# Hybrid encoder block on one Trainium2 core: the rows of two expert blocks gathered by one indirect transfer of 128 partitions and transposed together

## The chip, the cores and the metric

The kernel runs on 1 core of one Trainium2 chip. The metric is the device time of the core in microseconds. Before the change it is 1101.68 us, the median of 3 runs.

## The reference, cut to what matters

One pre-norm encoder layer for 512 tokens of width 1024, all in float32: a mixer (differential attention beside a gated linear recurrence), a residual, then a mixture of experts, a residual and a final norm. The change touches the experts alone. Each token is routed to 2 of 32 experts, and each expert is a gated MLP with its own three weight matrices (2 MB each).

```python
g_prob = softmax(xt @ w_gr + b_gr); p_top, g_top = top_k(g_prob, 1)          # one of 4 groups
e_prob = softmax(logits of the 8 experts of that group); top_k(e_prob, 2)     # two experts in it
for gi in range(N_GROUPS):
    a = einsum('nd,edf->nef', xt, w_gate[gi])      # D = 1024 -> F = 512
    u = einsum('nd,edf->nef', xt, w_up[gi])
    hid = silu(a) * u * combine[:, gi, :, None]
    y = y + einsum('nef,efd->nd', hid, w_down[gi]) # F = 512 -> D = 1024
```

## The kernel before, in words

The first 540 us are the mixer, its output projection and the router. The router builds a table of blocks: block `b` is expert `b` with up to `CAP = 64` of its tokens. An expert with more than 64 tokens gets a further block behind the 32 regular ones; here there is one, block 32, so that 33 blocks run. The columns of the table are `tab_token` (which row of the normed activations in DRAM belongs in each of the 64 places; an empty place holds an index out of bounds, which the transfer skips), `tab_pair` (where the result row goes) and `tab_weight`. Every column repeats its 64 places on partitions 64 to 127, so that a block's column can be read on either half. `TABW = MAXB + PREF` is the width of the table.

The loops are written by engine, each engine with its own program, with semaphores between them; there is no scheduler. Block `b = 2 t + p`: `t` counts pairs, `p` is 0 or 1 and picks the buffer.

- **SP** loads weights into `ring[0]` and `ring[1]`, which hold one expert each (`w_gate`, `w_up`, `w_down`); expert 2 has a buffer of its own (`extra_gate`, `extra_rest`). `refill(q, e, done)` loads the first halves of gate and up when PE is half through its gate and up products of the block that used the buffer (`gate_up_half`), the second halves when it is through (`gate_up`), and down when the down products are done (`down_done`). All are on one DMA queue (q1).
- **POOL** copies 64 token indices to `idx_g[:, p]` and gathers 64 rows of 4 KB from DRAM to `xg[p]` (L628, L630, queue q0), one transfer a block; the gather of block `b + 2` is issued just behind the scatter of block `b - 1`. It scatters each block's 64 result rows (`ysb[p]`) to DRAM (L646).
- **PE**, per block: 16 gate and up products (L1535; each shows as two matrix instructions), then `turn_rows(b + 1)`, the 8 transposes of the next block's rows `xg` (L1521), then 4 transposes of `hid` (L1543), then 8 down products (L1555).
- **ACT**: silu (L1233), `leave_xT` (the 8 transposes out of PSUM to `xT[1 - p]`, L1228), `hidT` (L1236), and half of the result (L1242).
- **DVE**: `hid` = up times weight times silu (L1024), and the other half of the result (L1029).

At the end SP loads the scattered rows back, and POOL, DVE and ACT sum, norm and store them.

Of the kernel before, what the change touches and what calls it, by code (L numbers as in the profile page):

```python
# [45 lines left out]
NG, NE, NX = 4, 8, 32  # L46
F = 512
NF = F // P
CAP = 64
MAXB = (2 * T - NX) // CAP + NX + 1  # L50
PREF = 2
TABW = MAXB + PREF
LEVELS = (64, 32, 16, 8, 4, 2)
NOPAIR = 1 << 20
# [83 lines left out]
def encoder_block(nc, a, out):  # L138
    const_at = small_constants()[1]
    scratch_h = nc.dram_tensor("normed_rows", [T, D], F32, kind="Internal").ap()  # L140
# [11 lines left out]
    with ctx:  # L152
# [47 lines left out]
        keep = region(128 * KB, end)  # L200
# [8 lines left out]
        tab_token = keep("tab_token", [TABW, 1], I32)  # L209
        tab_pair = keep("tab_pair", [TABW, 1], I32)  # L210
        tab_weight = keep("tab_weight", [TABW, 1])
        eid = keep("eid", [MAXB - NX + 1], I32)
        idx_g = keep("idx_g", [2, 1], I32)
        idx_s = keep("idx_s", [2, 1], I32)
        wslot = keep("wslot", [2, 1])
        done_flag = keep("done_flag", [8])
        shared = 128 * KB + sum(
            (4 * n + 31) // 32 * 32 for n in
            (sum(n for _, n in const_at.values()), 2 * P, D, D, NK + 2, 8, 64, NG + NX, TABW, TABW, TABW,
             MAXB - NX + 1, 2, 2, 2, 8))  # L220
        front2 = region(shared, end)
        catT = front2("catT", [2 * H, T])
        qe = front2("qe", [3, 8, P])
# [13 lines left out]
        route_at = region(shared + 32 * KB, end)  # L237
        x2 = region(shared + 16 * KB, shared + 32 * KB)("x2", [NT, D])
        moe = region(shared, shared + 32 * KB)
        xg = [moe(f"xg{p}", [D]) for p in range(2)]  # L240
        xT = [moe(f"xT{p}", [NK, CAP]) for p in range(2)]
# [19 lines left out]
        ps = ctx.enter_context(nc.psum_tensor("ps", [P, 8, 512], F32))  # L261
# [5 lines left out]
        ident, before, ones = cc("ident"), cc("before"), cc("ones")  # L267
# [7 lines left out]
        def sem(name):  # L275
            return ctx.enter_context(nc.semaphore(name))
# [15 lines left out]
        gathered = [sem(f"gathered{p}") for p in range(2)]  # L292
# [65 lines left out]
        ranked = sem("ranked")  # L358
# [7 lines left out]
        idx_ready = sem("idx_ready")  # L366
        sidx_ready = sem("sidx_ready")
        xT_ps = sem("xT_ps")
        xT_sb = sem("xT_sb")
# [49 lines left out]
        def _(sp):  # L419
# [86 lines left out]
            sp.dma_start(extra_rest[:, NK * F:], w_down[2]).then_inc(extra_in[2], 16)  # L506
            sp.wait_ge(routed, 1)

            for p in range(2):
                sp.wait_ge(gathered[p], 16)  # L510
            sp.dma_start(extra_rest[:, 0:NK * F], w_up[2]).then_inc(extra_in[1], 16)

            def refill(q, e, done):
# [35 lines left out]
        def _(pool):  # L549
# [73 lines left out]
            pool.wait_ge(tabled, 3)  # L623
            pool.wait_ge(rows_out, NT * 16)

            def gather(b, p):

                pool.tensor_copy(idx_g[0:CAP, p, :], tab_token[0:CAP, b, :]).then_inc(idx_ready, 1)  # L628
                wait_apart(pool, tabled, 3, (idx_ready, b + 1))
                pool.indirect_dma_start(xg[p][0:CAP, :], None, scratch_h,  # L630
                                        bass.IndirectOffsetOnAxis(ap=idx_g[0:CAP, p, :], axis=0), bounds_check=T - 1,
                                        oob_is_err=False).then_inc(gathered[p], 16)

            def scatter(t, p, first):

                b = 2 * t + p
                pool.wait_ge(xT_ps, b + 1)
                gather(b + PREF, p)
                if not first:

                    pool.wait_ge(scattered[p], 16 * t)
                pool.tensor_copy(idx_s[0:CAP, p, :], tab_pair[0:CAP, b, :]).then_inc(sidx_ready, 1)
                wait_apart(pool, tabled, 3, (sidx_ready, b + 1))
                pool.wait_ge(y_lo, b + 1)
# [5 lines left out]
            gather(0, 0)  # L650
            gather(1, 1)
            for p in range(2):
                scatter(0, p, True)
            with pool.Fori(1, NX // 2) as t:
# [32 lines left out]
        def _(dve):  # L687
# [328 lines left out]
            dve.tensor_copy(tab_weight[:, :, 0], ps[:, 4, 2 * TABW:3 * TABW]).then_inc(tabled, 1)  # L1016
            dve.wait_ge(tabled, 3)

            def expert(t, p, first):
                b = 2 * t + p  # L1020
                dve.tensor_copy(wslot[CAP:P, p, :], tab_weight[CAP:P, b, :]).then_inc(w_ready, 1)
                dve.wait_ge(w_ready, b + 1)
                dve.wait_ge(silu_done, b + 1)
                dve.scalar_tensor_tensor(hid[p][CAP:P, :], ps[CAP:P, 2 + p, :], wslot[CAP:P, p, :], sl[p][CAP:P, :],  # L1024
                                         ALU.mult, ALU.mult).then_inc(hid_done, 1)
                dve.wait_ge(down_done, b + 1)
                if not first:
                    dve.wait_ge(scattered[p], 16 * t)
                dve.tensor_copy(ysb[p][0:CAP, F:], ps[CAP:P, 6 + p, :]).then_inc(y_hi, 1)  # L1029

            for p in range(2):
                expert(0, p, True)
            with dve.Fori(1, NX // 2) as t:
# [22 lines left out]
        def _(act):  # L1056
# [169 lines left out]
            def leave_xT(b, p):  # L1226
                act.wait_ge(xT_ps, b + 1)
                act.activation(xT[p][:, :, :].rearrange("p k s -> p (k s)"), ps[:, p, :], ACT.Copy).then_inc(xT_sb, 1)  # L1228

            def expert(t, p, first):  # L1230
                b = 2 * t + p
                act.wait_ge(gate_up, b + 1)
                act.activation(sl[p][CAP:P, :], ps[0:CAP, 2 + p, :], ACT.Silu).then_inc(silu_done, 1)  # L1233
                leave_xT(b + 1, 1 - p)
                act.wait_ge(hidT_ps, b + 1)
                act.activation(hidT[p][:, :, :].rearrange("p k s -> p (k s)"), ps[:, 4 + p, 0:NF * CAP],  # L1236
                               ACT.Copy).then_inc(hidT_sb, 1)
                act.wait_ge(down_done, b + 1)
                if not first:
# [4 lines left out]
            leave_xT(0, 0)  # L1244
            for p in range(2):
                expert(0, p, True)
            with act.Fori(1, NX // 2) as t:
# [14 lines left out]
        def _(pe):  # L1262
# [251 lines left out]
                                start=i == 0, stop=i == 2 * NT - 1)  # L1514
            ins.then_inc(table_ps, 1)

            def turn_rows(b, p, t):

                wait_apart(pe, ranked, 1, (gathered[p], 16 * t + 16))
                for k in range(NK):  # L1520
                    ins = pe.transpose(ps[:, p, k * CAP:(k + 1) * CAP],  # L1521
                                       xg[p][0:CAP, :].rearrange("s (f k) -> s k f", k=NK)[:, k, :], ident[0:CAP, 0:CAP])
                ins.then_inc(xT_ps, 1)

            def expert(t, p, first, weights):

                b = 2 * t + p
                (gate, up, down), (gate_here, up_here, down_here) = weights

                pe.wait_ge(xT_sb, b + 1)  # L1530
                pe.wait_ge(*gate_here)
                pe.wait_ge(*up_here)
                for k in range(NK):
                    for n, (tensor, at) in enumerate((gate, up)):
                        ins = pe.matmul(ps[n * CAP:(n + 1) * CAP, 2 + p, :], xT[p][:, k, :],  # L1535
                                        tensor[:, at + k * F:at + (k + 1) * F], start=k == 0, stop=k == NK - 1)
                    if k == NK // 2 - 1:
                        ins.then_inc(gate_up_half, 1)
                ins.then_inc(gate_up, 1)
                turn_rows(b + 1, 1 - p, t + p)  # L1540
                wait_apart(pe, ranked, 1, (hid_done, b + 1))
                for k in range(NF):
                    ins = pe.transpose(ps[:, 4 + p, k * CAP:(k + 1) * CAP],  # L1543
                                       hid[p][CAP:P, :].rearrange("s (f k) -> s k f", k=NF)[:, k, :], ident[CAP:P, CAP:P])
                ins.then_inc(hidT_ps, 1)
                pe.wait_ge(hidT_sb, b + 1)
                pe.wait_ge(*down_here)
                if not first:
# [16 lines left out]
            turn_rows(0, 0, 0)  # L1565
# [31 lines left out]
```

## Time and profile before

| | |
|---|---|
| runs | 1101.68 us median (1101.64 to 1102.52) |
| profiled execution | 1101.49 us, of which its span is 1099.6 us |
| mean granted TensorE clock | 0.934 |
| busy share of the span | PE 84%, DVE 40%, ACT 23%, POOL 22% |
| HBM traffic | 251.26 MB read, 12.85 MB written |

Busy time is summed over instructions of one engine; an engine whose busy share is high need not be what the end waits for. The chain that ended last is followed back from the last instruction. Times inside the span are us from its start. The granted clock is a share of 2.4 GHz, so that 0.50 is the lower of its two levels, 1.2 GHz.

### The profile page before, as it was taken

The numbers are of one execution on the slowest core, as the hardware profiler recorded it, in microseconds if no ns is written. First come the engines' busy times: TensorE is split into PE (matmuls) and PEld (weight loads), VectorE is DVE, ScalarE is ACT, GpSimd is POOL, SyncE is SP. The second block draws the span as 40 slices with busy tenths as digits, with TensorE's granted clock in tenths as the row PEclk, the third lists the DMA queues.
The fourth block names the chain that finished last, engine by engine and source line by source line (L and its number), as shares of the span: only waits on it lengthen the run. The fifth ranks groups of instructions, "written<-read, shape, count | busy, mean of one in ns | idle before, by whom it ended". The sixth has DMA issues, their size and how long they took to land.

```text
span 1099.6 us, 11910 instructions
## 1 busy us (share of the span) xinstructions
PE 919.2 (84%) x3990; PEld 469.9 (43%) x3990; DVE 439.1 (40%) x596; ACT 247.6 (23%) x527; POOL 240.6 (22%) x297
## 2 busy tenths in 40 slices
PE   6998998899899979996499998888788886987760
PEld 3444664466446635755233333333333332333320
DVE  1563898399759965965411111010100100001005
ACT  3124323432442253113011111111111111111111
POOL 1020442053215332511111111111011011011116
PEclk9999999999999989999599999998998989889985
DMA  9520202020200062019597999999999999999915
GB/s 290 196 76 2 77 1 77 0 76 0 76 0 0 0 209 102 1 56 416 194 404 286 402 415 419 417 416 418 401 406 410 393 409 388 388 394 401 378 64 218
DMA packets 76025, 255.03 MB, mean 232 GB/s; under 512 B 14558, under 2 KB 47582, under 8 KB 55136
## 3 DMA queue, kind: packets, MB, share of 16 engines
q1 hardware_dynamic: 70560, 246.30, 57.9%
q0 software_dynamic: 5440, 8.41, 2.4%
q8 instruction: 14, 0.23, 0.1%
q14 instruction: 11, 0.09, 0.0%
HBM read 251.26 MB, written 12.85 MB: 240 GB/s over the span
## 4 chain that ended last, share of the span: by engine, by line
PE 43%; DMA 29%; DVE 14%; issue 5%; ACT 5%; POOL 2%; SPq 1%; DVEq 0%; POOLq 0%; ACTq 0%
DMA ring<-in_w_up 27%; PE ps L1535 14%; PE ps L1292 9%; PE ps L1301 5%; DVE sg L732 4%; PE ps L1427 4%; PE ps L1555 3%; PE ps L1385 2%; DVE square L752 1%; DVE picked L778 1%; PE ps L1340 1%; ACT probs L1112 1%; PE ps L1350 1%; PE ps L1370 1%; DVE qe L822 1%
## 5 line engine op out<-in xcount | busy, mean ns | idle before, releaser
L1535 PE MATMUL ps<-ring,xT 128*64 128x512 f32 x1024 | 233.7, 610 | 42.9 <-DMA ring<-in_w_up 42.3
L1292 PE MATMUL ps<-w_sb,hT 128*128 128x512 f32 x512 | 232.6, 602 | 3.8 <-DMA w_sb<-in_w_in 3.0
L1535 PEld LDWEIGHTS ps<-ring,xT 128*64 128x64 f32 x1024 | 84.6, 140 | 190.3 <-issue 189.4
L1555 PE MATMUL ps<-ring,hidT 128*64 128x512 f32 x512 | 140.0, 697 | 17.8 <-ACT hidT L1236 17.8
L1292 PEld LDWEIGHTS ps<-w_sb,hT 128*128 128x128 f32 x512 | 96.4, 193 | 117.2 <-issue 107.3
L1024 DVE SCALAR_TENSOR_TENSOR hid<-ps,wslot,sl 64x512 f32<-64x512 f32 x33 | 25.0, 756 | 280.4 <-ACT sl L1233 280.4
L646 POOL DMA_INDIRECT pair_rows<-ysb,idx_s x33 | 30.5, 923 | 421.3 <-DVE ysb L1029 421.3
L600 POOL TENSOR_TENSOR ke<-decay,turned 128x896 f32<-128x896 f32 x32 | 69.4, 2169 | 149.4 <-ACT decay L1134 149.4
L1029 DVE COPY ysb<-ps 64x512 f32<-64x512 f32 x33 | 22.9, 693 | 193.1 <-PE ps L1555 193.1
L1555 PEld LDWEIGHTS ps<-ring,hidT 128*64 128x64 f32 x512 | 42.6, 158 | 91.2 <-issue 80.2
L1233 ACT ACTIVATE sl<-ps 64x512 f32<-64x512 f32 x33 | 19.4, 588 | 260.1 <-PE ps L1535 260.1
L781 DVE TENSOR_REDUCE pairs_sb<-picked 128x128 f32<-128x1024 f32 x32 | 61.8, 1930 | 1.1
L822 DVE TENSOR_TENSOR qe<-decay,turned 128x896 f32<-128x896 f32 x32 | 60.3, 1883 | 0.0
L732 DVE RECIPROCAL sg<-sg 128x512 f32<-128x512 f32 x16 | 53.5, 3347 | 16.7 <-ACT sg L1089 16.7
L1301 PE MATMUL ps<-w_sb,catT 128*128 128x512 f32 x128 | 58.3, 601 | 0.8 <-ACT catT L1180 0.8
L1427 PEld LDWEIGHTS ps<-qe,ke 128*128 128x128 f32 x384 | 47.7, 192 | 17.9 <-issue 13.4
L1242 ACT ACTIVATE ysb<-ps 64x512 f32<-64x512 f32 x33 | 19.5, 590 | 152.3 <-PE ps L1555 152.3
L1427 PE MATMUL ps<-qe,ke 128*128 128x128 f32 x384 | 48.3, 276 | 1.5 <-DVE picked L778 1.5
L1521 PEld LDWEIGHTS ps<-cst,xg 64*128 64x128 f32 x272 | 32.5, 200 | 32.0 <-issue 32.0
L778 DVE TENSOR_TENSOR picked<-ps,picks_sb 128x1024 f32<-128x1024 f32 x32 | 39.1, 1221 | 8.8 <-PE ps L1427 8.5
L1521 PE MATMUL ps<-cst,xg 64*128 64x64 f32 x272 | 37.2, 278 | 4.9 <-DMA xg<-normed_rows,idx_g 4.9
L630 POOL DMA_INDIRECT xg<-normed_rows,idx_g x35 | 33.7, 964 | 29.2 <-POOL idx_g L628 29.2
(196 smaller groups left out, 974.4 us busy)
## 6 DMA issues: line engine op xcount, KB each, us to landing
ring<-in_w_gate SPq DMA_DIRECT2D x64, 1024.0 KB, 17.4
ring<-in_w_up SPq DMA_DIRECT2D x64, 1024.0 KB, 20.5
ring<-in_w_down SPq DMA_DIRECT2D x32, 2048.0 KB, 22.3
w_sb<-in_w_in SPq DMA_DIRECT2D x64, 256.0 KB, 4.5
w_sb<-in_w_out SPq DMA_DIRECT2D x8, 512.0 KB, 6.4
y_pairs<-pair_rows SPq DMA_DIRECT2D x8, 512.0 KB, 7.4
x_sb<-in_x SPq DMA_DIRECT2D x4, 512.0 KB, 6.0
extra_gate<-in_w_gate SPq DMA_DIRECT2D x1, 2048.0 KB, 10.9
```

The lines of the kernel that those rows point to most:

```text
L600: pool.tensor_tensor(ke[:, b, :, :], decay[:, b, 1:8, :], kT.unsqueeze(1).to_broadcast([P, 7, P]), ALU.mult).then_inc(k_scaled, 1)
L630: pool.indirect_dma_start(xg[p][0:CAP, :], None, scratch_h, bass.IndirectOffsetOnAxis(ap=idx_g[0:CAP, p, :], axis=0), bounds_check=T - 1, ...
L732: dve.reciprocal(sg[:, j, :, :], sg[:, j, :, :]).then_inc(gated, 1)
L778: dve.tensor_tensor(picked[:, :, :], ps[:, 4:6, :].rearrange("p a (b t) -> p (a b) t", t=P), picks_sb[:, i // NT, :, :], ALU.mult).then_in ...
L781: dve.tensor_reduce(pairs_sb[:, i % 2, :], picked[:, :, :].rearrange("p l t -> p t l"), X, ALU.add).then_inc(pairs_left, 1)
L822: dve.tensor_tensor(qe[:, i % 3, 0:7, :], decay[:, b, 0:7, :], qT.unsqueeze(1).to_broadcast([P, 7, P]), ALU.mult).then_inc(q_scaled, 1)
L1292: ins = pe.matmul(ps[:, j % 2, :], hT[:, k, j * P:(j + 1) * P], w_sb[:, (2 * k + n) * 512:(2 * k + n + 1) * 512], start=k == 0, stop=k == ...
L1301: ins = pe.matmul(ps[:, bank, :], catT[:, k, q // 2 * P:(q // 2 + 1) * P], w_sb[:, at:at + 512], start=start and k == chunks[0], stop=stop ...
L1427: ins = pe.matmul(to, left, right, start=True, stop=True)
L1521: ins = pe.transpose(ps[:, p, k * CAP:(k + 1) * CAP], xg[p][0:CAP, :].rearrange("s (f k) -> s k f", k=NK)[:, k, :], ident[0:CAP, 0:CAP])
L1535: ins = pe.matmul(ps[n * CAP:(n + 1) * CAP, 2 + p, :], xT[p][:, k, :], tensor[:, at + k * F:at + (k + 1) * F], start=k == 0, stop=k == NK - 1)
L1555: ins = pe.matmul(ps[n * CAP:(n + 1) * CAP, 6 + p, :], hidT[p][:, k, :], tensor[:, at + k * D + n * 512:at + k * D + (n + 1) * 512], start ...
```

## The change

`xg` and `xT` are one buffer each instead of two. One gather brings the rows of blocks `2 t` (partitions 0 to 63) and `2 t + 1` (64 to 127). PE transposes the pair with 8 transposes of 128 columns, once a pair, behind the gate and up products of the second block of the pair before. ACT takes the first four out of PSUM and DVE the other four. The index copies move from POOL to DVE, 64 partitions each, two a pair, right behind DVE's share of `xT`. The table is two columns wider (`PREF = 4`).

```diff
-PREF = 2
+PREF = 4
...
-            for p in range(2):
-                sp.wait_ge(gathered[p], 16)
+            sp.wait_ge(gathered, 16)
             sp.dma_start(extra_rest[:, 0:NK * F], w_up[2]).then_inc(extra_in[1], 16)
...
-            def gather(b, p):
-
-                pool.tensor_copy(idx_g[0:CAP, p, :], tab_token[0:CAP, b, :]).then_inc(idx_ready, 1)
-                wait_apart(pool, tabled, 3, (idx_ready, b + 1))
-                pool.indirect_dma_start(xg[p][0:CAP, :], None, scratch_h,
...
+            def gather(t):
+
+                wait_apart(pool, tabled, 3, (idx_ready, 2 * t + 2))
+                pool.indirect_dma_start(xg[:, :], None, scratch_h,
...
-                pool.wait_ge(xT_ps, b + 1)
-                gather(b + PREF, p)
+                if p == 0:
+
+                    pool.wait_ge(xT_ps, t + 1)
+                    gather(t + 1)
...
+            def place_rows(t):
+                dve.tensor_copy(idx_g[0:CAP, :], tab_token[0:CAP, 2 * t, :]).then_inc(idx_ready, 1)
+                dve.tensor_copy(idx_g[CAP:P, :], tab_token[CAP:P, 2 * t + 1, :]).then_inc(idx_ready, 1)
+
+            def leave_xT(t):
+                dve.wait_ge(xT_ps, t + 1)
+                dve.tensor_copy(xT[:, NK // 2:, :].rearrange("p k s -> p (k s)"), ps[:, 1, :]).then_inc(xT_hi, 1)
+                place_rows(t + 1)
...
-                act.activation(xT[p][:, :, :].rearrange("p k s -> p (k s)"), ps[:, p, :], ACT.Copy).then_inc(xT_sb, 1)
+                act.activation(xT[:, 0:NK // 2, :].rearrange("p k s -> p (k s)"), ps[:, 0, :], ACT.Copy).then_inc(xT_lo, 1)
...
-                leave_xT(b + 1, 1 - p)
+                if p == 1:
+                    leave_xT(t + 1)
...
-                    ins = pe.transpose(ps[:, p, k * CAP:(k + 1) * CAP],
-                                       xg[p][0:CAP, :].rearrange("s (f k) -> s k f", k=NK)[:, k, :], ident[0:CAP, 0:CAP])
+                    ins = pe.transpose(ps[:, k // 4, k % 4 * P:(k % 4 + 1) * P],
+                                       xg[:, :].rearrange("s (f k) -> s k f", k=NK)[:, k, :], ident)
...
-                turn_rows(b + 1, 1 - p, t + p)
+                if p == 1:
+                    turn_rows(t + 1)
```

PE's order before, from the first gathered rows on: the transposes of block 0, its gate and up products, the transposes of block 1, those of `hid`, the down products, and block 1 in the same way.

```order
L1521 MATMUL ps<-cst,xg_101 128x64 [waits gathered0,ranked]
L1521 MATMUL ps<-cst,xg_101 128x64 x7
L1535 MATMUL ps<-ring_53,xT_103 64x512 [waits up_in0,gate_in0,xT_sb]
L1535 MATMUL ps<-ring_53,xT_103 64x512 x15
L1521 MATMUL ps<-cst,xg_102 128x64 [waits gathered1,ranked]
L1521 MATMUL ps<-cst,xg_102 128x64 x7
L1543 MATMUL ps<-cst,hid_107 128x64 [waits hid_done,ranked]
L1543 MATMUL ps<-cst,hid_107 128x64 x3
L1555 MATMUL ps<-ring_53,hidT_109 64x512 [waits down_in0,hidT_sb]
L1555 MATMUL ps<-ring_53,hidT_109 64x512 x7
```

The same place after the change, down to the second block's transposes.

```order
L1535 MATMUL ps<-cst,xg 128x128 [waits gathered,ranked]
L1535 MATMUL ps<-cst,xg 128x128 x7
L1551 MATMUL ps<-ring_53,xT 64x512 [waits gate_in0,up_in0,xT_hi,xT_lo]
L1551 MATMUL ps<-ring_53,xT 64x512 x15
L1560 MATMUL ps<-cst,hid_105 128x64 [waits hid_done,ranked]
L1560 MATMUL ps<-cst,hid_105 128x64 x3
L1572 MATMUL ps<-ring_53,hidT_107 64x512 [waits down_in0,hidT_sb]
L1572 MATMUL ps<-ring_53,hidT_107 64x512 x7
L1551 MATMUL ps<-ring_54,xT 64x512 [waits up_in1,gate_in1]
L1551 MATMUL ps<-ring_54,xT 64x512 x15
L1535 MATMUL ps<-cst,xg 128x128 [waits gathered,ranked]
L1535 MATMUL ps<-cst,xg 128x128 x7
```

The transposes behind the first block's gate and up products are gone; those behind the second's are 128 columns wide and now wait for a transfer of 128 rows.

DVE's order before, from the end of the table to the second block.

```order
L1016 COPY tab_weight<-ps 128x50
L1021 COPY wslot<-tab_weight 64x1 [waits tabled]
L1024 SCALAR_TENSOR_TENSOR hid_107<-ps,wslot,sl_105 64x512 [waits silu_done,w_ready]
L1029 COPY ysb_111<-ps 64x512 [waits down_done]
L1021 COPY wslot<-tab_weight 64x1
L1024 SCALAR_TENSOR_TENSOR hid_108<-ps,wslot,sl_106 64x512 [waits silu_done,w_ready]
L1029 COPY ysb_112<-ps 64x512 [waits down_done]
```

And after the change, from the end of the table to the second block's result.

```order
L1016 COPY tab_weight<-ps 128x52
L1020 COPY idx_g<-tab_token 64x1 [waits tabled]
L1021 COPY idx_g<-tab_token 64x1
L1025 COPY xT<-ps 128x512 [waits xT_ps]
L1020 COPY idx_g<-tab_token 64x1
L1021 COPY idx_g<-tab_token 64x1
L1030 COPY wslot<-tab_weight 64x1
L1033 SCALAR_TENSOR_TENSOR hid_105<-ps,wslot,sl_103 64x512 [waits silu_done,w_ready]
L1040 COPY ysb_109<-ps 64x512 [waits down_done]
L1030 COPY wslot<-tab_weight 64x1
L1033 SCALAR_TENSOR_TENSOR hid_106<-ps,wslot,sl_104 64x512 [waits silu_done,w_ready]
L1025 COPY xT<-ps 128x512 [waits xT_ps]
```

The index copies stand ahead of the first gather on DVE, and half of `xT` stands on DVE between `hid` and the result of every second block.

## Rows read from the trace of the kernel before

**Rows 1.** The page's DMA queues: packets, MB, share of 16 engines over the span.

```profile
q1 hardware_dynamic: 70560, 246.30, 57.9%
q0 software_dynamic: 5440, 8.41, 2.4%
```

**Rows 2.** The chain that ended last: start us, us, what; table to block 0.

```profile
533.09 4.38 PE ps L1513 x16
...
539.21 3.01 DMA xg<-normed_rows,idx_g
542.36 1.12 PE ps L1521 x8
543.50 0.61 ACT xT L1228
544.15 9.26 PE ps L1535 x32
```

**Rows 3.** The same chain, block 1 and the start of block 2.

```profile
559.82 6.89 PE ps L1535 x32
566.74 0.60 ACT sl L1233
567.44 0.77 DVE hid L1024
568.34 0.67 PE ps L1543 x4
...
569.47 3.65 PE ps L1555 x16
573.13 6.89 PE ps L1535 x32
```

**Rows 4.** The same chain from 663 us: first and last of its 12 loads.

```profile
663.86 22.55 DMA ring<-in_w_up
...
1025.83 23.81 DMA ring<-in_w_up
```

**Rows 5.** Stretches: PE, PEld, DVE, ACT, POOL busy (instructions), granted clock, DMA share, GB/s.

```profile
584.00:592.00 8.00, 8.00 (x34) 2.44 (x32) 0.84 (x2) 0.59 (x1) 1.41 (x3) 0.87 0.16 50
600.00:1040.00 440.00, 367.68 (x1654) 152.20 (x1652) 44.05 (x83) 58.88 (x109) 63.71 (x112) 0.94 1.01 406
1040.00:1050.00 10.00, 7.16 (x38) 3.15 (x36) 1.60 (x3) 2.16 (x4) 0.35 (x1) 1.00 0.42 178
```

**Rows 6.** Timeline of SP's issues: the load that block 3's half-way point releases.

```profile
591.66 0.34 SPq L479 DMA_DIRECT2D ring<-in_w_gate  x1
```

**Rows 7.** Timeline of POOL: the first index copy and the first two gathers.

```profile
538.07 0.18 POOL L628 COPY idx_g<-tab_token 64x1 int32<-64x1 int32 x1 [32.04 <-DVE tab_weight L1016]
539.21 1.19 POOL L630 DMA_INDIRECT xg<-normed_rows,idx_g  x1 [0.96 <-POOL idx_g L628]
...
541.46 0.96 POOL L630 DMA_INDIRECT xg<-normed_rows,idx_g  x1 [0.84 <-POOL idx_g L628]
```

**Rows 8.** Timeline of block 1's 64-wide transposes; POOL's scatter and gather in one block.

```profile
566.62 1.09 PE L1521 MATMUL ps<-cst,xg 64*128 64x64 f32 x8
...
616.52 0.92 POOL L646 DMA_INDIRECT pair_rows<-ysb,idx_s  x1 [10.46 <-DVE ysb L1029]
...
618.47 0.96 POOL L630 DMA_INDIRECT xg<-normed_rows,idx_g  x1 [0.83 <-POOL idx_g L628]
```

**Rows 9.** The chain in the router's stage: 8 transposes of 128 columns.

```profile
505.10 1.09 PE ps L1494 x8
```

**Rows 10.** Timeline of PE: block 2's down products.

```profile
582.77 5.26 PE L1555 MATMUL ps<-extra_rest,hidT 128*64 128x512 f32 x16 [0.47 <-ACT hidT L1236]
```

**Rows 11.** The gathered tile: us from issue to landing over the 35 gathers.

```profile
DMA to landing us min/median/max: 3.0/8.1/11.0
```

**Rows 12.** Timeline of DVE: half a result out of PSUM; an operation on the whole table.

```profile
531.56 0.99 DVE L998 TENSOR_TENSOR values<-wide,cst 128x800 f32<-128x800 f32 x1
...
559.87 0.69 DVE L1029 COPY ysb<-ps 64x512 f32<-64x512 f32 x1 [4.98 <-PE ps L1555]
```

More of the change, by code:

```diff
@@ L212, in encoder_block @@
         eid = keep("eid", [MAXB - NX + 1], I32)
-        idx_g = keep("idx_g", [2, 1], I32)
+        idx_g = keep("idx_g", [1], I32)
         idx_s = keep("idx_s", [2, 1], I32)
@@ L219, in encoder_block @@
             (sum(n for _, n in const_at.values()), 2 * P, D, D, NK + 2, 8, 64, NG + NX, TABW, TABW, TABW,
-             MAXB - NX + 1, 2, 2, 2, 8))
+             MAXB - NX + 1, 1, 2, 2, 8))
         front2 = region(shared, end)
@@ L239, in encoder_block @@
         moe = region(shared, shared + 32 * KB)
-        xg = [moe(f"xg{p}", [D]) for p in range(2)]
-        xT = [moe(f"xT{p}", [NK, CAP]) for p in range(2)]
+        xg = moe("xg", [D])
+        xT = moe("xT", [NK, P])
         sl = [moe(f"sl{p}", [F]) for p in range(2)]
@@ L291, in encoder_block @@
         extra_in = [sem(f"extra_in{n}") for n in range(3)]
-        gathered = [sem(f"gathered{p}") for p in range(2)]
+        gathered = sem("gathered")
         scattered = [sem(f"scattered{p}") for p in range(2)]
@@ L368, in encoder_block @@
         xT_ps = sem("xT_ps")
-        xT_sb = sem("xT_sb")
+        xT_lo = sem("xT_lo")
+        xT_hi = sem("xT_hi")
         gate_up_half = sem("gate_up_half")
@@ L624, in _ @@
             pool.wait_ge(rows_out, NT * 16)
-            def gather(b, p):
-                pool.tensor_copy(idx_g[0:CAP, p, :], tab_token[0:CAP, b, :]).then_inc(idx_ready, 1)
-                wait_apart(pool, tabled, 3, (idx_ready, b + 1))
-                pool.indirect_dma_start(xg[p][0:CAP, :], None, scratch_h,
-                                        bass.IndirectOffsetOnAxis(ap=idx_g[0:CAP, p, :], axis=0), bounds_check=T - 1,
-                                        oob_is_err=False).then_inc(gathered[p], 16)
+            def gather(t):
+                wait_apart(pool, tabled, 3, (idx_ready, 2 * t + 2))
+                pool.indirect_dma_start(xg[:, :], None, scratch_h,
+                                        bass.IndirectOffsetOnAxis(ap=idx_g[:, :], axis=0), bounds_check=T - 1,
+                                        oob_is_err=False).then_inc(gathered, 16)
             def scatter(t, p, first):
                 b = 2 * t + p
-                pool.wait_ge(xT_ps, b + 1)
-                gather(b + PREF, p)
+                if p == 0:
+                    pool.wait_ge(xT_ps, t + 1)
+                    gather(t + 1)
                 if not first:
@@ L648, in scatter @@
                                         oob_is_err=False).then_inc(scattered[p], 16)
-            gather(0, 0)
-            gather(1, 1)
+            gather(0)
             for p in range(2):
@@ L1029, in expert @@
                 dve.tensor_copy(ysb[p][0:CAP, F:], ps[CAP:P, 6 + p, :]).then_inc(y_hi, 1)
+            place_rows(0)
+            leave_xT(0)
             for p in range(2):
@@ L1224, in _, with leave_xT @@
             act.activation(rs[:, 20:24], rs[:, 16:20], ACT.Exp).then_inc(route_exp, 1)
-            def leave_xT(b, p):
-                act.wait_ge(xT_ps, b + 1)
-                act.activation(xT[p][:, :, :].rearrange("p k s -> p (k s)"), ps[:, p, :], ACT.Copy).then_inc(xT_sb, 1)
+            def leave_xT(t):
+                act.wait_ge(xT_ps, t + 1)
+                act.activation(xT[:, 0:NK // 2, :].rearrange("p k s -> p (k s)"), ps[:, 0, :], ACT.Copy).then_inc(xT_lo, 1)
             def expert(t, p, first):
@@ L1233, in expert @@
                 act.activation(sl[p][CAP:P, :], ps[0:CAP, 2 + p, :], ACT.Silu).then_inc(silu_done, 1)
-                leave_xT(b + 1, 1 - p)
+                if p == 1:
+                    leave_xT(t + 1)
                 act.wait_ge(hidT_ps, b + 1)
@@ L1242, in expert @@
                 act.activation(ysb[p][0:CAP, 0:F], ps[0:CAP, 6 + p, :], ACT.Copy).then_inc(y_lo, 1)
-            leave_xT(0, 0)
+            leave_xT(0)
             for p in range(2):
@@ L1515, in _, with turn_rows @@
             ins.then_inc(table_ps, 1)
-            def turn_rows(b, p, t):
-                wait_apart(pe, ranked, 1, (gathered[p], 16 * t + 16))
+            def turn_rows(t):
+                wait_apart(pe, ranked, 1, (gathered, 16 * t + 16))
                 for k in range(NK):
-                    ins = pe.transpose(ps[:, p, k * CAP:(k + 1) * CAP],
-                                       xg[p][0:CAP, :].rearrange("s (f k) -> s k f", k=NK)[:, k, :], ident[0:CAP, 0:CAP])
+                    ins = pe.transpose(ps[:, k // 4, k % 4 * P:(k % 4 + 1) * P],
+                                       xg[:, :].rearrange("s (f k) -> s k f", k=NK)[:, k, :], ident)
                 ins.then_inc(xT_ps, 1)
@@ L1528, in expert @@
                 (gate, up, down), (gate_here, up_here, down_here) = weights
-                pe.wait_ge(xT_sb, b + 1)
+                if p == 0:
+                    pe.wait_ge(xT_lo, t + 1)
+                    pe.wait_ge(xT_hi, t + 1)
                 pe.wait_ge(*gate_here)
@@ L1534, in expert @@
                     for n, (tensor, at) in enumerate((gate, up)):
-                        ins = pe.matmul(ps[n * CAP:(n + 1) * CAP, 2 + p, :], xT[p][:, k, :],
+                        ins = pe.matmul(ps[n * CAP:(n + 1) * CAP, 2 + p, :], xT[:, k, p * CAP:(p + 1) * CAP],
                                         tensor[:, at + k * F:at + (k + 1) * F], start=k == 0, stop=k == NK - 1)
@@ L1539, in expert @@
                 ins.then_inc(gate_up, 1)
-                turn_rows(b + 1, 1 - p, t + p)
+                if p == 1:
+                    turn_rows(t + 1)
                 wait_apart(pe, ranked, 1, (hid_done, b + 1))
@@ L1563, in in_ring @@
                         ((gate_in[q], 32 * turn), (up_in[q], 32 * turn), (down_in[q], 16 * turn)))
-            turn_rows(0, 0, 0)
+            turn_rows(0)
             expert(0, 0, True, in_ring(0, 1))
```

## The prediction, made before the changed kernel ran

> **What bounds the kernel now.** I read the chain of waits first, then DMA share and rate by stretches, then the timelines of PE, POOL, DVE and SP around the gathers. The expert stage has two parts with different limits.
>
> In the first part PE's own order is the limit. Block 1 starts at 559.82 and block 2 at 573.13, 13.31 us a block [rows 3]. The chain in it runs gate and up products, silu on ACT, `hid` on DVE, transposes of `hid`, `hidT`, down products. The transposes of the gathered rows (L1521) are not in it: they run from 566.62 to 567.71 [rows 8], while PE waits for ACT and DVE until 568.34 [rows 3].
>
> In the second part the DMA engines are the limit. From 600 to 1040 us their share is 1.01 at 406 GB/s [rows 5], and the chain goes from one load of up weights to the next: 12 of them, the first landing at 663.86 + 22.55 = 686.41, the last at 1025.83 + 23.81 = 1049.64 [rows 4]. Eleven steps of two blocks make 363.2 / 22 = 16.5 us a block. PE could do one in about 13.3, so it has some 3 us to spare in each.
>
> Two places tie the parts to the end. Between 584 and 592 the DMA share is only 0.16 [rows 5]: the loads ahead are done, and the next is released by block 3's half-way point at 591.66 [rows 6]. From there the queue never runs dry. So what moves PE ahead of 591.66 moves the end by as much, and what moves PE behind it moves nothing until it exceeds the 3 us. The other place is the end of the loads: from 1040 to 1050 the share is 0.42 [rows 5] though the last load lands at 1049.64. The 16 engines do not finish together; on average an engine is done (1 - 0.42) x 10 = 5.8 us ahead of the last one. A load counts as landed with its last engine, so the slowest engine sets the end.
>
> **The change, part by part.**
>
> *PE.* There are 34 groups of 8 transposes before (for blocks 0 to 33), and by the new order 17 after, one a pair. A group of 64 columns takes 1.09 us [rows 8]; 8 transposes of 128 columns in the router's stage take 1.09 us too [rows 9]. So 17 x 1.09 = 18.5 us of busy time goes. I cost it at nothing: in both kinds of block, silu (0.60) and `hid` (0.77) fill the 568.34 - 566.71 = 1.63 us between the products' end and the transposes of `hid` [rows 3]. The new group of a second block fits the same 1.63 us. Without that cover, say at twice the time, 2.18, it would cost 0.5 us for each of the two such blocks ahead of 591.66, 1.1 us in all.
>
> *ACT and DVE.* ACT keeps one copy of 128 x 512 in every second block and loses the other. DVE takes a copy of 128 x 512 in each second block, behind `hid`. The nearest row is its copy of 64 x 512 at 0.69 [rows 12]. With the two index copies (0.18 each where POOL does them [rows 7]) that is 1.05 us. Queued behind it is only DVE's half of the result, which waits for the down products; these end 569.47 + 3.65 = 573.12, and `hid` ends at 568.21 [rows 3]. So 4.9 us cover 1.05: nothing.
>
> *POOL and the gathers.* A gather now moves 128 rows. The one for blocks 2t+2 and 2t+3 is issued behind the scatter of block 2t-1 and used behind the products of block 2t+1, as block 2t+2's was. The row's case: block 0's result has left PSUM at 559.87 + 0.69 = 560.56 [rows 12]; POOL starts an indirect transfer 0.96 us behind what releases it [rows 7], and the gather 1.95 us behind the scatter [rows 8]: 563.5. The rows are used behind the next block's products, at 573.13 + 6.89 = 580.0, 16.5 us later, and no landing took over 11.0 [rows 11]. Costs nothing; twice the median of 8.1 would still fit.
>
> *The start.* Here the gather is on the path [rows 2], four terms:
> - Index copies: POOL's starts at 538.07, the transfer at 539.21 [rows 7]. After, two on DVE, then the same 0.96 us. 0 to 0.2, I take 0.1.
> - 128 rows instead of 64. From below 0, from above the distance of the two first gathers, 541.46 - 539.21 = 2.25 [rows 7], if the descriptors are made row by row. I take the data alone: at most 64 further rows of 4 KB at the 406 GB/s of [rows 5], 0.65 us; the lower end is nearer, because the issue took 1.19 us once and 0.96 later for the same 64 rows [rows 7] and so holds much that is not per row.
> - Both halves of `xT` are waited for; DVE's takes 0.69 [rows 12] against ACT's 0.61 [rows 2]: 0.1.
> - The table is 52 wide instead of 50: 4% of PE's 4.38 us [rows 2], 0.17, and 4% of five DVE operations of at most 0.99 us [rows 12], at most 0.2. I take 0.3.
>
> Sum: 0.1 + 0.65 + 0.1 + 0.3 = 1.15, between 0.3 and 2.85. It is ahead of 591.66, so it counts in full.
>
> *Number of packets.* Before, 35 gathers and 33 scatters of 64 places with 16 completions each make 68 x 80 = 5440 packets, just what the page counts on q0 [rows 1]; so an empty place costs a packet as well. After, 18 gathers of 128 and 33 scatters make 18 x 144 + 33 x 80 = 5232, 208 fewer. All 5440 took 2.4% of 1099.6 us, 26.4 us [rows 1]; at that mean 208 are 1.0 us, but those dropped are the small ones (8.41 MB are some 2050 packets of 4 KB). 0 to -1.0, I take -0.3.
>
> *Where the rows go.* The real rows are the same: 8.41 MB is 2 x 1024 rows of 4 KB, gathered and scattered. What can change is which engines carry them. Most blocks are about half full (1024 rows on 33 blocks), so a gather's real rows are its first ones, and the lag of 5.8 us [rows 5] is what I put down to such an uneven load of q0. Half of the bytes are gathers, so their part is about 2.9 us. From below the change takes it all (-2.9), from above it doubles (+2.9). I take 0, since no row tells the two apart.
>
> The Trainium skill has a rule here ("DMA: Bandwidth & Descriptors", section on the descriptor swizzle): in a transfer to 128 partitions, engine 0 writes partitions 0 to 3 and 32 to 35, and so on, engines 8 to 15 serving partitions 64 and up. By it a pair's real rows, at the front of both halves, would lie on all 16 engines, four each, and the lag would stay or shrink. No row here shows a 128-row gather, so the sum does without it.
>
> Sum: +1.15 - 0.3 = +0.85. The profiled execution took 1101.49; that gives **1102.3 us**, 0.6 above the median of 1101.68. A measurement of this kernel tells about 0.2%, 2.2 us, from no change: 1099.5 to 1103.9.
>
> **The rivals.**
>
> *A, the forecast:* hidden everywhere but at the start, 1102.3. For it: the chain holds neither L1521 nor L1228 after block 0. Chance 0.58.
>
> *B, slower: the pair's rows fall on fewer engines.* One transfer of 128 places may give each engine 8 neighbouring places instead of 4. Then full and empty stretches are longer, the slowest engine gets more rows, and gathers' share of the lag doubles: +2.9, 1105.2. It decides once the lag grows by 1.6 us. For it: the end does hang on the slowest engine [rows 5]. Against it: the first half's rows could as well go elsewhere than the second's. Chance 0.24.
>
> *C, faster: they fall on more.* The gathers' part of the lag goes: -2.9, 1099.4, just past the bound. Chance 0.12.
>
> *D, slower: the clock.* Block 2's down products took 5.26 us where block 1's took 3.65 [rows 10, 3]; the granted clock over 584 to 592 was 0.87 [rows 5]. Ahead of it stood the wait for `hid`, in which PE did only transposes. In first blocks PE now does nothing in that wait. Each such stretch more ahead of 591.66 costs 1.6 us; two make 1105.5. One less, by a shift of the start, gives 1100.7, still within the bound. Chance of two more: 0.04.
>
> *E: all of PE's saved time counts*, 18.5 us, 1083. The chain speaks against it, as the work lies beside ACT and DVE. Chance 0.02, with C for faster.
>
> **How the numbers follow.** A, with its own ends of 0.3 and 2.85 at the start, -1.0 for packets and one slow stretch either way, holds 1099.5 to 1103.9 mostly. Range: 1099.0 to 1106.0, which takes in B and most of C. Faster: C and E, 0.14. Slower: B and D, 0.28. Same: 0.58.
>
> **What the profile after would show.** q0 with 5232 packets and 8.4 MB; 136 transposes of 128 x 128, 8 of them in about 1.1 us; the same 13.3 us a block ahead of the release of the 591.66 load, that release about 1.2 us later; the first products at about 545.3 instead of 544.15; share 1.0 to about 1040 and then the tail. A tail with a mean of more than 5.8 us shows B, a shorter one C. The prediction is wrong if the rate from 600 to 1040 differs from 406 GB/s by more than 0.5%, or if PE waits for `xg` anywhere behind block 0.

## The result, and the profile after

| | before | after |
|---|---|---|
| runs | 1101.78 us median (1101.64 to 1102.52) | 1082.09 us median (1081.97 to 1083.76) |
| profiled execution | 1101.49, span 1099.6 | 1082.16, span 1080.2 |

The ratio is 0.9831 with an interval of 0.9816 to 0.9845: 1.7% faster. The forecast was 1102.3, its range 1099.0 to 1106.0, its chance of faster 0.14. The time fell 16.9 us below the range. Ratios use the fast runs alone, those within 1.5% of their kernel's fastest; of all runs below this leaves out one, of e2.

Three marks that both chains have divide the difference of the spans, 19.4 us. First the chain from the table to block 0 (start us, us, what), for [rows 2], and block 1 in it, for [rows 3]:

```profile
531.67 4.54 PE ps L1527 x16
...
538.12 4.57 DMA xg<-normed_rows,idx_g
...
542.82 1.96 PE ps L1535 x8
...
545.60 9.33 PE ps L1551 x32
...
561.34 6.89 PE ps L1551 x32
...
570.99 3.65 PE ps L1572 x16
...
574.64 6.89 PE ps L1551 x32
```

The way from the table's products to the first expert products grew from 11.06 us (533.09 to 544.15) to 13.93 (531.67 to 545.60). The first gather landed after 4.57 us instead of 3.01; it brings 68 real rows where the one before brought 18. The first transposes took 1.96 instead of 1.12; PE's granted clock over 542 to 545 us was 0.50 in both kernels. This whole way began 1.4 us earlier, with what stands ahead of it. A block still takes 574.64 - 561.34 = 13.30 us.

The release of block 3's half-way point, in SP's timeline, for [rows 6]:

```profile
593.23 0.34 SPq L480 DMA_DIRECT2D ring<-in_w_gate  x1
```

It is 1.57 us later than before. That is the first mark, and so far the change costs near what was expected. In e11, the changed kernel once more, this load is issued at 592.60, so that the mark moves by some 0.6 us from one execution to another.

The loads in the chain, first and last of 11, for [rows 4], and a piece of the tail behind them:

```profile
695.64 20.39 DMA ring<-in_w_up
...
1009.29 23.30 DMA ring<-in_w_up
...
1042.57 3.68 PE ps L1572 x16
```

Ten steps of two blocks, from the landing at 716.03 to the one at 1032.59, make 15.8 us a block instead of 16.5. From the release to the last landing it was 1049.64 - 591.66 = 458.0 us before and is 1032.59 - 593.23 = 439.4 now: **-18.6**. From the last landing to the end of the span it was 49.96 us and is 47.61: -2.35, of which 1.69 is the last down product, whose row was

```profile
1059.63 5.37 PE ps L1555 x16
```

before, against 3.68 above. The sum is 1.57 - 18.6 - 2.35 = -19.4.

So the time came from the part in which the DMA engines are the limit. The stretches say how. The columns are busy us (instructions) of PE, PEld, DVE, ACT and POOL, the granted clock, the DMA share and GB/s. After, for [rows 5]:

```profile
584.00:592.00 8.00, 7.71 (x28) 2.41 (x30) 0.84 (x2) 0.82 (x2) 0.70 (x1) 0.79 0.14 54
...
600.00:1024.00 424.00, 346.19 (x1550) 136.57 (x1548) 56.89 (x122) 50.51 (x95) 45.21 (x70) 0.96 1.01 422
1024.00:1034.00 10.00, 7.90 (x40) 3.31 (x38) 2.59 (x6) 2.16 (x4) 0.76 (x1) 1.00 0.47 198
```

The DMA engines were busy all the time in both kernels, share 1.01. They moved 406 GB/s before and move 422 now. The same bytes at that rate take 440 x 406 / 422 = 423 us, 17 less. A share of 1.01 had hidden that a busy engine can be a slow one.

The lag at the end must be read up to the last landing, and the window 1024 to 1034 above runs 1.4 us past it. The ten us ahead of the landing, before and after:

```profile
1039.64:1049.64 10.00, 7.30 (x38) 3.09 (x34) 1.60 (x3) 2.16 (x4) 0.00 (x0) 1.00 0.44 185
```

```profile
1022.59:1032.59 10.00, 8.03 (x42) 3.22 (x38) 2.44 (x5) 2.16 (x4) 0.00 (x0) 1.00 0.58 245
```

The lag fell from (1 - 0.44) x 10 = 5.6 us (the prediction's 5.8 came from a window that ended 0.4 us past the landing) to (1 - 0.58) x 10 = 4.2. That is the direction of C, at half its size. It is 1.4 of the 18.6 us; the other 17.2 are the rate.

Where the rate was lost can be seen in the trace of before, in windows of 2 us behind the gather issued at 618.47 [rows 8]. The prediction makes no use of rows this short:

```profile
620.00:622.00 2.00, 2.00 (x12) 0.74 (x8) 0.00 (x0) 0.28 (x1) 0.00 (x0) 1.00 1.07 453
622.00:624.00 2.00, 1.36 (x11) 1.11 (x10) 0.76 (x1) 0.90 (x2) 0.00 (x0) 1.00 1.01 418
624.00:626.00 2.00, 1.55 (x8) 0.64 (x10) 0.00 (x0) 0.38 (x1) 0.00 (x0) 1.00 1.01 309
626.00:628.00 2.00, 2.00 (x12) 0.65 (x10) 0.00 (x0) 0.00 (x0) 0.00 (x0) 1.00 0.94 336
628.00:630.00 2.00, 2.00 (x12) 0.65 (x10) 0.84 (x2) 0.59 (x1) 0.28 (x1) 1.00 0.98 406
```

For 4 us the rate is 309 and 336 GB/s. After, the gather that POOL issues at 632.57 has no such dip behind it:

```profile
634.00:636.00 2.00, 2.00 (x12) 0.60 (x10) 0.00 (x0) 0.00 (x0) 0.00 (x0) 1.00 0.99 414
636.00:638.00 2.00, 0.63 (x4) 0.00 (x0) 0.64 (x1) 0.59 (x1) 0.00 (x0) 1.00 1.06 440
638.00:640.00 2.00, 0.98 (x6) 0.88 (x8) 0.12 (x1) 0.38 (x1) 0.00 (x0) 0.72 1.06 442
640.00:642.00 2.00, 2.00 (x6) 0.54 (x4) 0.00 (x0) 0.00 (x0) 0.00 (x0) 0.50 0.96 397
```

The packet records of the traces say that it is the weight loads' own packets that slow down. In the median, a weight packet of 8 KB takes 313 ns and one of 16 KB 614. Counted are those that start between 620 and 1030 us, and one is slow when it takes over 380 ns for each 8 KB. The excess is the time over 313 ns for each 8 KB, summed over all weight packets and divided by 16 engines:

| kernel | slow weight packets, of all | excess, us for each engine |
|---|---|---|
| before | 1321 of 16,174 | 16.2 |
| after | 8 of 16,817 | 1.7 |

Before, 1314 of the 8085 weight packets that started between the issue of a gather and its landing were slow, 16%, and 7 of the 8089 others, 0.1%.

The page's queue rows, for [rows 1], and the transposes (ns min/median/max, first and last start, form):

```profile
q1 hardware_dynamic: 70560, 246.30, 57.6%
q0 software_dynamic: 5232, 8.41, 2.2%
```

```profile
L1535 PE MATMUL ps<-cst,xg x136: 274/276/450, 542.8 to 1026.0; 128*128 128x128 f32 x136
```

Bytes are the same, packets of q0 are 5232 instead of 5440, transposes 136 instead of 272.

### The profile page after: what moved, and what is told of

Read it like the earlier page. It is cut to its first block, busy times and chain, and to the rows that moved or that the text cites. A ratio compares the mean times of both kernels' runs of the same rounds, so it can differ in the third digit from the quotient of the medians.

```text
span 1080.2 us, 11618 instructions
## 1 busy us (share of the span) xinstructions
PE 891.4 (83%) x3854; PEld 450.9 (42%) x3854; DVE 456.2 (42%) x649; ACT 237.4 (22%) x510; POOL 217.2 (20%) x245
## 3 DMA queue, kind: packets, MB, share of 16 engines
q0 software_dynamic: 5232, 8.41, 2.2%
## 4 chain that ended last, share of the span: by engine, by line
PE 45%; DMA 26%; DVE 14%; issue 6%; ACT 5%; POOL 1%; SPq 1%; DVEq 0%; POOLq 0%; ACTq 0%
DMA ring<-in_w_up 24%; PE ps L1551 14%; PE ps L1306 9%; PE ps L1315 5%; PE ps L1572 4%; DVE sg L732 4%; PE ps L1441 4%; PE ps L1399 2%; DVE square L752 1%; DVE picked L778 1%; ACT probs L1125 1%; PE ps L1354 1%; DVE hid L1033 1%; PE ps L1384 1%; PE ps L1560 1%
## 5 line engine op out<-in xcount | busy, mean ns | idle before, releaser
L1551 PE MATMUL ps<-ring,xT 128*64 128x512 f32 x1024 | 228.6, 598 | 33.1 <-DMA ring<-in_w_up 32.3
L1572 PE MATMUL ps<-ring,hidT 128*64 128x512 f32 x512 | 134.3, 672 | 19.1 <-ACT hidT L1250 19.1
L1246 ACT ACTIVATE sl<-ps 64x512 f32<-64x512 f32 x33 | 19.4, 588 | 244.4 <-PE ps L1551 244.4
L1560 PE MATMUL ps<-cst,hid 64*128 64x64 f32 x132 | 21.8, 285 | 36.5 <-DVE hid L1033 36.5
L1560 PEld LDWEIGHTS ps<-cst,hid 64*128 64x128 f32 x132 | 18.2, 209 | 53.5 <-issue 53.5
L1147 ACT ACTIVATE decay<-ps 128x1024 f32<-128x1024 f32 x32 | 32.7, 1021 | 23.7 <-PE ps L1399 23.7
## 6 DMA issues: line engine op xcount, KB each, us to landing
ring<-in_w_up SPq DMA_DIRECT2D x64, 1024.0 KB, 18.6
```

The source lines that it names most:

```text
L1551: ins = pe.matmul(ps[n * CAP:(n + 1) * CAP, 2 + p, :], xT[:, k, p * CAP:(p + 1) * CAP], tensor[:, at + k * F:at + (k + 1) * F], start=k == ...
L1560: ins = pe.transpose(ps[:, 4 + p, k * CAP:(k + 1) * CAP], hid[p][CAP:P, :].rearrange("s (f k) -> s k f", k=NF)[:, k, :], ident[CAP:P, CAP:P])
```

## The experiments

The theory after the result: **a gather into 64 partitions slows the weight packets beside it, one over 128 places does not.** The rivals were that half as many transfers, or the fewer transposes and waits, make the difference. A further one, the halves on which a gather's real rows lie, comes up with e3.

**e1: undo the width alone.** The changed kernel, with the pair brought by two transfers of 64 places each. Tiles, transposes and waits stay.

```diff
-                pool.indirect_dma_start(xg[:, :], ..., idx_g[:, :] ...)
+                for lo in (0, CAP):
+                    pool.indirect_dma_start(xg[lo:lo + CAP, :], ..., idx_g[0:CAP, lo // CAP:lo // CAP + 1] ...)
```

> The changed kernel with one thing undone: each pair's rows come by two transfers of 64 places (partitions 0 to 63, then 64 to 127) instead of one of 128. Theory W (a gather to 64 partitions slows the weight loads beside it, one of 128 places does not): back to about 1100 us, rate from 600 us on about 406 GB/s instead of 422. Theory N (the number of transfers counts, 18 against 35): back to about 1100 as well. Theory S (the saved work on PE, ACT and POOL made the gain): stays at 1082 to 1084.

Measured: 1109.31 us, ratio to before 1.0064 (1.0045 to 1.0082). The whole gain is gone and more, as the theory had it, but further than the 1100 it gave. From 700 to 960 us:

```profile
700.00:960.00 260.00, 200.14 (x874) 80.53 (x876) 32.72 (x72) 29.18 (x55) 30.86 (x45) 0.94 1.01 402
```

In the same stretch before it is 404 and after 423 GB/s. Slow weight packets: 1338 of 16,207, excess 17.5 us. Part of what this kernel loses against the one before lies ahead of the loads: its release, the load of [rows 6], comes at 596.07, 4.4 us later than before. This run undoes the width and doubles the number of transfers at once, so it does not tell these two apart.

**e2: keep the width, double the transfers.** The changed kernel, with two transfers of 128 places a pair, one behind the landing of the other, the first with its upper 64 places empty and the second with its lower. A constant changes with it, so that place 64 of an empty block holds a valid index, as place 0 does; e5 and e10 have the same.

```diff
-                pool.indirect_dma_start(xg[:, :], ..., idx_g[:, :] ...)
+                for n in range(2):
+                    pool.indirect_dma_start(xg[:, :], ..., idx_g[:, n:n + 1] ...)
+                    if n == 0:
+                        wait_apart(pool, tabled, 3, (gathered, 32 * t + 16))
...
+            dve.memset(idx_g[0:CAP, 1:2], NOPAIR)
+            dve.memset(idx_g[CAP:P, 0:1], NOPAIR)
```

> The changed kernel with two transfers of 128 places a pair, each half empty, the second one behind the landing of the first. W: 1083 to 1086 us (2 to 3 us for the longer start, rate stays at 422 GB/s). N: about 1100, rate 406. S: as W.

Measured: 1098.51 us (1089.73 to 1106.41), 0.9955 (0.9927 to 0.9984). That is not the 1083 to 1086 that the theory gave. The profiled execution took 1090.26, among the three shortest of ten, and in it the rate is back:

```profile
700.00:960.00 260.00, 209.30 (x942) 85.90 (x938) 35.10 (x75) 31.38 (x59) 38.12 (x53) 0.96 1.01 422
```

So in this execution the number of transfers does not lower the rate; q0 has 7824 packets here, half as many again. What this kernel pays shows in its waits (us in total, times, longest):

```profile
PE ps L1540 <- DMA xg<-normed_rows,idx_g: 18.0, 5, 10.6
```

The two transfers one behind the other land late, and PE waits for the rows five times, where after it waits once (6.6 us, block 0). That can explain 1090. The longer runs, 1098 us and more, were not profiled; their mean granted clock is 0.920 to 0.926, that of the shorter four 0.936 to 0.944, and why is open. So this kernel speaks by the rate of one execution alone, and it is e10 that settles the number of transfers.

**e3: width alone, in the kernel before.** One gather a block as before, over 128 places with the upper 64 empty.

```diff
-                pool.indirect_dma_start(xg[p][0:CAP, :], ..., idx_g[0:CAP, p, :] ...)
+                pool.indirect_dma_start(xg[p][:, :], ..., idx_g[:, p, :] ...)
...
+            pool.memset(idx_g[CAP:P, :, :], NOPAIR)
```

> The kernel before, its 64-place gathers made into 128-place ones whose upper 64 places are empty; nothing else of the change. W: rate 418 to 424 GB/s, 1084 to 1092 us (the real rows then lie on fewer DMA engines, so the last engine may lag more than before). N and S: 1101 to 1104, rate 406.

Measured: 1098.03 us (1096.31 to 1099.82), 0.9968 (0.9954 to 0.9981): a fifth of the gain, where the theory gave 1084 to 1092. In two stretches, this kernel:

```profile
600.00:840.00 240.00, 206.44 (x954) 85.84 (x952) 25.61 (x48) 34.53 (x64) 37.49 (x64) 0.95 1.01 418
840.00:1026.00 186.00, 150.76 (x660) 61.66 (x660) 17.60 (x33) 23.36 (x43) 25.77 (x44) 0.92 0.99 399
```

and the kernel before:

```profile
600.00:840.00 240.00, 206.33 (x950) 85.87 (x946) 25.60 (x48) 34.16 (x63) 36.41 (x64) 0.95 1.01 412
840.00:1026.00 186.00, 151.30 (x660) 62.10 (x660) 16.89 (x33) 23.15 (x43) 25.03 (x44) 0.92 1.01 397
```

The fall from the first stretch to the second is thus nothing of this kernel's own, and the width alone brings 6 and 2 GB/s. It does take most of the slow weight packets away: 269 of 16,413 are left of 1321, but a few of these take over 2 us, and the excess is still 9.0 us. Something else holds the rate down. My guess was balance: all real rows stand in the lower half of the places. The next kernel tests that.

**e10 and e11: the same, with the halves in turn.** As the last one, but the rows of second blocks (`p = 1`) stand in places 64 to 127, are transposed from there, and DVE copies the indices. One transfer a block and 16 transposes a pair, as before. The changed kernel itself ran beside it once more (e11).

```diff
-                pool.tensor_copy(idx_g[0:CAP, p, :], tab_token[0:CAP, b, :])
...
+            dve.memset(idx_g[:, :, :], NOPAIR)
+            def place_rows(b, p):
+                at = slice(p * CAP, p * CAP + CAP)
+                dve.tensor_copy(idx_g[at, p, :], tab_token[at, b, :])
...
-                       xg[p][0:CAP, :]...[:, k, :], ident[0:CAP, 0:CAP])
+                       xg[p][p * CAP:(p + 1) * CAP, :]...[:, k, :], ident[p * CAP:(p + 1) * CAP, p * CAP:(p + 1) * CAP])
```

> The kernel before, one gather a block as before, but of 128 places: a block with p = 0 has its rows in places 0 to 63, one with p = 1 in places 64 to 127, the other half empty; the transposes read that half, and the index copies are DVE's. 16 transposes a pair, as before. Theory W with the load of the DMA engines: the rows lie on them as in the changed kernel, so rate 422 to 424 GB/s and 1080 to 1085 us, and the pairing itself is worth nothing. If pairing or the fewer transposes matter: 1090 or more.

> The changed kernel itself once more, beside the run above on the same chip, for a comparison of the two: 1081 to 1084 us, rate 422 GB/s.

Measured: 1082.17 us (1080.47 to 1085.23), 0.9825 (0.981 to 0.9839), against 1082.85, 0.984 (0.9823 to 0.9857), of the changed kernel.

```profile
700.00:960.00 260.00, 216.80 (x992) 90.50 (x992) 28.13 (x66) 35.18 (x65) 35.11 (x49) 0.95 1.01 422
```

Slow weight packets: 7 of 16,767, excess 1.6 us. This is the whole gain without pairing: neither fewer transfers nor fewer transposes are worth anything that can be measured. The half in which the real rows stand is a second condition: the two wide kernels differ mainly in the half that takes the second block's rows, and 15.9 us lie between them. They also differ in who copies the indices, POOL or DVE, which no run tells apart; in e1 DVE copies them and the rate is 402.

**e4 and e5: what the gathers cost in all.** Both kernels, with one real row a block gathered (the other rows hold old values, so the experts compute on them), and all else kept.

```diff
-                pool.tensor_copy(idx_g[0:CAP, p, :], tab_token[0:CAP, b, :])
+                pool.tensor_copy(idx_g[0:1, p, :], tab_token[0:1, b, :])
```

> The kernel before with the indices of all but the first place of every gather set out of bounds: each 64-place gather then moves one row of 4 KB (the products run on stale rows). Theory W (64-place gathers slow the weight loads while their rows land): about 4 MB of gathered rows and all of the slowing go, rate 424 to 428 GB/s, 1073 to 1080 us. If the 64-place gathers cost only their bytes: 4 MB at 424 GB/s is 10 us, 1091 us.

> The changed kernel with one real row for each block in every gather of 128 places. W: the 128-place gathers cost only their bytes, 4 MB at 424 GB/s is 10 us: 1071 to 1075 us, within 4 us of the kernel before with one row. If they slow the weight loads too, the gain is above 14 us.

Measured: 1073.43 us (0.9754, 0.9727 to 0.9782) and 1070.23 us (0.9722, 0.9693 to 0.9751). Both stand at 423 GB/s. The row

```profile
700.00:960.00 260.00, 220.79 (x1015) 92.01 (x1010) 26.70 (x50) 36.49 (x68) 37.41 (x67) 0.95 1.01 423
```

is the kernel before, with its 64-place gathers nearly empty and its scatters whole. Before ran at 1100.06 beside them, so the gathered rows cost it 26.6 us. The 8.41 - 4.36 = 4.05 MB saved are 9.6 us at 423 GB/s; the other 17.0 us are the slowing. For the changed kernel, by e11's ratio, the rows cost 0.984 x 1100.06 - 1070.23 = 12.2 us, 2.6 beyond their bytes. With hardly any rows the change is worth 1073.43 - 1070.23 = 3.2 us, with them, by the same ratio, 17.6. What the 3.2 are is not shown.

**e8 and e9: another queue, the same bytes.** The changed kernel with 14 further plain loads of 256 KB on SP's queue, once to 64 partitions of 4 KB and once to 128 partitions of 2 KB.

```diff
+            def load_spare():
+                sp.dma_start(spare[0:CAP, :], w_down[5][0:CAP, 0:D])             # one kernel
+                sp.dma_start(spare[:, 0:D // 2], w_down[5][:, 0:D // 2])         # the other
```

> The changed kernel with 14 further plain loads of 256 KB on SP's own queue, one a pair, to a spare buffer on partitions 0 to 63 (4 KB each). Theory P (any transfer to 64 partitions slows the weight loads beside it, plain or indirect): bytes 3.7 MB at 424 GB/s, 8.7 us, and about 0.55 us or more of slowing each, 1097 to 1106 us, rate below 420 GB/s. Theory I (only indirect gathers, on POOL's queue, do it): 1090 to 1092 us.

> The same 14 further loads of 256 KB, to all 128 partitions (2 KB each). P and I: bytes alone, 1089 to 1092 us, rate 423 GB/s.

Measured: 1121.65 us (1.0197, 1.0168 to 1.0226) and 1090.17 us (0.9906, 0.9878 to 0.9934). To 64 partitions, and then to 128:

```profile
700.00:960.00 260.00, 198.16 (x833) 76.48 (x834) 30.15 (x65) 27.01 (x51) 23.71 (x37) 0.91 1.01 395
```

```profile
700.00:960.00 260.00, 206.97 (x904) 81.48 (x902) 33.51 (x72) 29.77 (x56) 25.84 (x40) 0.94 1.01 423
```

The bytes alone, 3.67 MB, are 8.7 us at 423 GB/s, and over 1082.09 the wide loads cost 8.1. The narrow ones cost 39.6. The difference is 31.5 / 14 = 2.2 us for each load, more than the theory's 1097 to 1106 allowed. Slow weight packets: 1362 of 15,406 beside the narrow loads, excess 24.8 us, and 19 of 16,618 beside the wide ones, excess 2.0. So the slowing needs no gather, no index and not POOL's queue, and it is not a matter of empty places, as these loads have none; it comes with the 64 partitions. The packets differ too, 4 KB and 2 KB, but the narrow kernel has the larger ones, and e2's wide gathers bring rows of 4 KB at 422.

**e6: the lag at the end.** The changed kernel, with the tokens' places in a bit-reversed order, so that a block's real rows spread over its 64 places.

```diff
-        "place": every(np.arange(P) % CAP),
+        "place": every([int(f"{p % CAP:06b}"[::-1], 2) for p in range(P)]),
```

> The changed kernel with each block's tokens spread over its 64 places in bit-reversed order instead of lying in the first ones (one constant), so that the real rows fall evenly on the DMA engines. Theory L (the unequal load of the engines makes the lag of 5 to 6 us at the end of the loads): the DMA share stays near 1 until 2 us before the last load, 1077 to 1080 us. If the lag has another cause: 1082.

Measured: 1083.33 us (1082.02 to 1084.67), 0.9829 (0.981 to 0.9848), no different, and not the 1077 to 1080 expected from an unequal load. The ten us ahead of its last landing:

```profile
1023.89:1033.89 10.00, 6.83 (x36) 2.87 (x32) 2.59 (x6) 2.16 (x4) 0.55 (x1) 1.00 0.62 263
```

The lag is 3.8 us where the changed kernel has 4.2. So spreading the rows hardly touches it, and whatever makes most of the lag in the changed kernel, it is not that the real rows stand in the first places. What a lag costs is not tested by this run.

## Why the prediction was wrong

**The step that failed: "Where the rows go", taken at 0 within ±2.9.** It asked only which engines carry a gather's rows, and bounded the answer by the lag of 5.8 us. It had no term for what a gather does to the weight packets beside it, and so let the DMA stage stand at 406 GB/s. Measured, the stage went to 422 GB/s and from 458.0 to 439.4 us: -18.6 in place of 0, of which the rate is 17.2 and the shorter lag 1.4. The forecast was +0.85 and the profiled executions differ by 1082.16 - 1101.49 = -19.33; of these 20.2 us this term is 18.6, and the clock at the last down product is 1.7. The prediction named the sign of this failure itself, a rate that differs from 406 by more than 0.5%, but gave it no rival and no chance.

The error had a source in the reading. The 406 was a mean over 440 us, and its share of 1.01 was taken for an engine at its best. Windows of 2 us, on the trace of before alone, show 453 beside 309 GB/s with the share near 1 in both. The two windows of the dip lose 2 x (1 - 309 / 406) + 2 x (1 - 336 / 406) = 0.8 us against the mean, and the 440 us hold 440 / 16.5 = 27 gathers: some 22 us, if all were like this one. This is a rough estimate from a single dip, against a mean that holds the dips itself. That the change would remove them could not be known, but it gives the term a lower end near -22 and not at -2.9.

What is shown of the cause: transfers to 64 partitions slow the weight loads beside them, on either queue (e1, e8), and transfers over 128 places don't, even where half of them are empty, as long as the real rows fall on both halves in turn (e2, e10). Where they always fall on the lower half, the width alone brings a fifth of the gain (e3, 1098.03 us). The count of transfers or transposes does not matter (e10). A 64-place gather whose rows are spread over its places was not run. What is argued only: why. No row of a profile names which engine writes which partition. The Trainium skill ("SBUF — State Buffer", section on Door 1, the DMA port swizzle) has partitions 0 to 63 on 8 of 16 ports, and ("DMA: Bandwidth & Descriptors", section on the descriptor swizzle) in a 128-partition transfer each engine on a port of its own. By these, a narrow transfer would bring the engines of the upper ports to the lower ones, where they meet the weight packets of others. No run shows this meeting of packets. e3 and e2 fit it in part: the transfers of e3 and the first of each pair in e2 fill only partitions 0 to 63 too, with 128 places, and slow packets are 269 in e3 against 1321 before. Which partitions are written is thus not enough to make the slow packets; who writes them may be what counts. The same DMA page's rules for kernel authors advise one 128-partition transfer in place of two to disjoint halves. e1 against the changed kernel agrees with the advice, 1109.31 to 1082.09. The reason that it gives is that the two share engines; the two wide transfers a pair of e10 cost nothing, so here sharing engines is not enough to make the loss.

**The steps one by one.**

- *PE, 18.5 us of transposes cost nothing:* right. 8 transposes of 128 columns take 1.16 us, a block 13.30 as before, and e10, which keeps 16 a pair, is as fast.
- *ACT, DVE, POOL, nothing:* right; PE waits for `xg` at block 0 alone, 6.6 us.
- *The start, +1.15 between 0.3 and 2.85:* mis-sized. From the table's products to the first expert products it is +2.9. The gather's landing is +1.56, where 0.65 was taken and 2.25 was the bound, and this for 50 more real rows, not 64; the first transposes, at a granted clock of 0.50, are +0.84, which was no term at all. What reached the release was +1.57, near the 1.2 forecast, by luck: the way began 1.4 us earlier.
- *Packets, -0.3:* the count of 5232 is exact. Its time was not told apart.
- *A, hidden everywhere but at the start:* right for the engines, wrong for the kernel.
- *B and C, the lag:* B is refuted. The lag went from 5.6 to 4.2 us, the direction of C at half its size; e6 shows that the first places are not what makes the rest.
- *D, the clock:* not ahead of 591.66, where block 2's down products take 5.31 us against 5.26. A stretch of that kind did go at the end, 3.68 for 5.37, in the faster direction.
- *E, 1083:* the measured time is close to it, but its mechanism is refuted. With 16 transposes a pair, e10 takes 1082.17.

## What to carry over

Where the DMA engines are the limit, do not take a share of 1.0 for a rate at its best; here it stood over 309 and 453 GB/s alike. Look at GB/s in windows of 2 us and ask which transfer stands behind each dip. Where a small transfer to 64 partitions runs beside loads to all 128, widen it, if need be with empty places, and let its real rows fall on both halves in turn; here this was worth 1.7%, with the pairing or without, and the width alone a fifth of that. What the saved work of the other engines adds must be asked of a kernel that keeps it, as e10 did, and here it was nothing.

## What the runs showed that was not expected

- A plain load of 256 KB to 64 partitions cost 2.2 us more than the same bytes to 128, where the weight loads filled the engines (395 against 423 GB/s).
- With 128-place gathers whose real rows are always in the lower half the rate is 418 GB/s, then 399; before it is 412, then 397, and with the halves in turn 421 in both stretches.
- The empty places that keep it whole cost little: e10 has 7680 packets on q0 where the changed kernel has 5232, and the same time.
- The first 128-place gather, 68 real rows with nothing beside it, lands after 4.57 us, the 64-place one with 18 after 3.01.
- Scatters of 64 places do no such harm: with them whole and the gathers nearly empty the rate is 423 GB/s, and before, outside the gathers, 0.1% of the weight packets are slow.
